# Expert products of a mixture-of-experts block in three rounded passes instead of full fp32 products

## The diff under test

The 24 products of a unit are done in three passes each, on rounded operands. ScalarE rounds each half chunk (128x1024) of expert weights into one of four places (`EXPERT_PLACES = 4`, a place holds the high and the low part of a half), VectorE forms the remainder. ScalarE also rounds the turned rows and the turned hidden activations, and VectorE forms their remainders from PSUM; the two halves of `unit_y` are both moved by ScalarE. TensorE waits for the low part of each half, and a place is free for half t when TensorE has done half t - 4. A slot of the ring is free when both halves of its chunk have been split (`expert_low_split`), no longer when TensorE has used it. Halves are numbered through the unit: 8 to 11 gate, 12 to 15 up, 16 to 19 down in a turn of the loop, and 20 to 23 are the gate of the next turn.

```diff
+        unit_high = arena_round[:, 5120:5120 + D]
+        unit_low, expert_hid_low = arena_round[:, 0:D], arena_round[:, D:D + D_FF]
+        expert_parts = arena_round[:, 10240:10240 + EXPERT_PLACES * 2 * HALF * P]\
+            .rearrange("p (s b n) -> p s b n", s=EXPERT_PLACES, b=2)
...
+        def expert_high_act(act, t, i=None):
+            n = MOE_FIRST + t // 2
+            seen = 16 * (n // RING + 1)
+            act.wait_ge(loaded[n % RING], seen if i is None else i * (16 * UNIT_CHUNKS // RING) + seen)
+            if t >= EXPERT_PLACES:
+                used = t - EXPERT_PLACES
+                act.wait_ge(*(streamed.at("expert half", used) if i is None else streamed.at("expert half", used, i=i)))
+            nc.scalar.activation(expert_parts[:, t % EXPERT_PLACES, 0, :], expert_half(t), ACT.Copy).then_inc(expert_high_split, 1)
...
+        def expert_low_dve(dve, t, i=None):
+            high, low = expert_parts[:, t % EXPERT_PLACES, 0, :], expert_parts[:, t % EXPERT_PLACES, 1, :]
+            dve.wait_ge(expert_high_split, t + 1 if i is None else i * UNIT_HALVES + t + 1)
+            nc.vector.tensor_tensor(low, expert_half(t), high.bitcast(F32), ALU.subtract).then_inc(expert_low_split, 1)
...
                 for j in range(UNIT_CHUNKS):
                     n = MOE_FIRST + 4 + j
-                    if j >= RING:
-                        sp.wait_ge(*streamed.at("chunk", n - RING, i=i))
-                    else:
-                        sp.wait_ge(*streamed.at("chunk", n + UNIT_CHUNKS - RING, i=i - 1))
+                    sp.wait_ge(expert_low_split, i * UNIT_HALVES + 2 * (4 + j - RING) + 2)
                     load(n, expert_chunk(next_ if j < 4 else this, j))
...
+            def expert_product(bank, t, o, i, high, low, start, stop):
+                if o == 0:
+                    pe.wait_ge(expert_low_split, t + 1 if i is None else i * UNIT_HALVES + t + 1)
+                chunks.step(4)
+                w = expert_parts[:, t % EXPERT_PLACES, :, o * 512:(o + 1) * 512]
+                pe.matmul(ps[:, bank, :], high, w[:, 0, :], start=start, stop=False)
+                pe.matmul(ps[:, bank, :], high, w[:, 1, :], start=False, stop=False)
+                return pe.matmul(ps[:, bank, :], low, w[:, 0, :], start=False, stop=stop)
...
+            for t in range(EXPERT_PLACES):
+                expert_high_act(act, t)
             move_rows("first rows", 0)
...
             with repeated(act, UNITS - 1, signals["act"]) as i:
+                for t in range(12, 15):
+                    expert_high_act(act, t, i)
                 act.wait_ge(*streamed.at("moe", "gate", i=i))
                 act.wait_ge(*fused.at("moe", "hid", i=i - 1))
                 nc.scalar.activation(tmp[:, 0, :], ps[:, 0, :], ACT.Silu).then_inc(*gated.on("moe"))
+                expert_high_act(act, 15, i)
                 act.wait_ge(*turned.at("moe", "hid", i=i))
                 move_hidden("moe", "hid_t")
-                act.wait_ge(*turned.at("moe", "rows", 0, i=i))
-                move_rows("moe", "rows")
-                act.wait_ge(*streamed.at("moe", "down", 0, i=i))
+                for t in range(16, 19):
+                    expert_high_act(act, t, i)
+                move_rows_of(i)
+                for t in range(19, 23):
+                    expert_high_act(act, t, i)
+                act.wait_ge(*streamed.at("moe", "down", i=i))
                 act.wait_ge(rows_stored, i * 16 + 16 * 4)
                 move_y("moe", "y")
+                expert_high_act(act, 23, i)
...
             with repeated(dve, UNITS - 1, signals["dve"]) as i:
+                for t in range(12, 16):
+                    expert_low_dve(dve, t, i)
+                dve.wait_ge(*act_moved.at("moe", "hid_t", i=i))
+                low_hidden("moe", "hid_t")
+                for t in range(16, 19):
+                    expert_low_dve(dve, t, i)
                 dve.wait_ge(*gated.at("moe", i=i))
                 dve.wait_ge(*streamed.at("moe", "up", i=i))
                 hidden(R["w"][:, bass.ds(i + 1, 1)], "moe", "hid")
-                dve.wait_ge(*turned.at("moe", "rows", 1, i=i))
-                move_rows("moe", "rows")
-                dve.wait_ge(*streamed.at("moe", "down", 1, i=i))
-                dve.wait_ge(rows_stored, i * 16 + 16 * 4)
-                move_y("moe", "y")
+                low_rows("moe", "rows", i=i)
+                for t in range(19, 24):
+                    expert_low_dve(dve, t, i)
```

More of the change, by code:

```diff
@@ L40 @@
 HALF = 8
+EXPERT_PLACES = 4
 SPLITS = 3
@@ L56 @@
 UNIT_CHUNKS = 3 * D * D_FF // (P * CHUNK)
+UNIT_HALVES = 2 * UNIT_CHUNKS
 TOP = 2
@@ L2037, in _ @@
                 n = MOE_FIRST + j
-                sp.wait_ge(*streamed.at("chunk", n - RING))
+                if n - RING < MOE_FIRST:
+                    sp.wait_ge(*streamed.at("chunk", n - RING))
+                else:
+                    sp.wait_ge(expert_low_split, 2 * (j - RING) + 2)
                 load(n, expert_chunk(first, j))
@@ L2042, in _ @@
                 n = MOE_FIRST + 4 + j
-                sp.wait_ge(*(streamed.at("chunk", n - RING, i=0) if j >= RING else streamed.at("chunk", n - RING)))
+                sp.wait_ge(expert_low_split, 2 * (4 + j - RING) + 2)
                 load(n, expert_chunk(second if j < 4 else first, j))
@@ L2067, in _ @@
                     sp.wait_ge(low_split, SPLIT_HALVES * layer[0] + 2 * (last - OUT2_FIRST[layer[0]]) + 2)
-                elif last < after - 2:
-                    sp.wait_ge(*streamed.at("chunk", last - (UNITS - 2) * UNIT_CHUNKS))
+                elif last < after:
+                    sp.wait_ge(expert_low_split, 2 * (last - MOE_FIRST) + 2)
                 else:
@@ L2112, in store_unit @@
             def store_unit(u, moved):
-                for m in moved:
-                    pool.wait_ge(*m)
+                pool.wait_ge(*moved)
                 nc.gpsimd.dma_start(y_rows[u * P:(u + 1) * P, :], unit_y).then_inc(rows_stored, 16)
@@ L2312, in turn_hidden, with down @@
                 mm.then_inc(*turned.on(*key))
-            def down(i, *key):
+            def down(t0, i, *key):
                 for k in range(4):
                     for half in range(2):
-                        w = take(pe, i, count=4)
-                        mm = pe.matmul(ps[:, 5 + half, :], hid_t[:, k, :], w, start=(k == 0), stop=(k == 3))
-                        if k == 3:
-                            mm.then_inc(*streamed.on(*key, half, also=chunk_end()))
-                        elif chunk_end():
-                            mm.then_inc(*streamed.on(*chunk_end()))
+                        mm = expert_product(5 + half, t0 + k, half, i, expert_hid_high[:, k * P:(k + 1) * P],
+                                            expert_hid_low[:, k * P:(k + 1) * P], k == 0, k == 3)
+                    mm.then_inc(*streamed.on(*(("last half", k) if i is None else ("expert half", t0 + k)),
+                                             also=key if k == 3 else None))
             assert chunks.block == MOE_FIRST * BLOCKS
@@ L2531, in move_hidden @@
             def move_hidden(*key):
-                nc.scalar.activation(hid_t.rearrange("p a b -> p (a b)"), ps[:, 4, :], ACT.Copy).then_inc(*act_moved.on(*key))
+                nc.scalar.activation(expert_hid_high, ps[:, 4, :], ACT.Copy).then_inc(*act_moved.on(*key))
             def move_y(*key):
-                nc.scalar.activation(unit_y[:, 0:512], ps[:, 5, :], ACT.Copy).then_inc(*act_moved.on(*key))
-            act.wait_ge(*turned.at("first rows", 0, 0))
+                for part in range(2):
+                    nc.scalar.activation(unit_y[:, part * 512:(part + 1) * 512], ps[:, 5 + part, :], ACT.Copy)\
+                        .then_inc(*act_moved.on(*key, part))
@@ L2538, in _ @@
+            for t in range(EXPERT_PLACES):
+                expert_high_act(act, t)
             move_rows("first rows", 0)
+            for t in range(4, 7):
+                expert_high_act(act, t)
             act.wait_ge(*streamed.at("moe", "first gate"))
             nc.scalar.activation(tmp[:, 0, :], ps[:, 0, :], ACT.Silu).then_inc(*gated.on("moe", "first"))
-            act.wait_ge(*turned.at("first rows", 1, 0))
+            for t in range(7, 11):
+                expert_high_act(act, t)
@@ L2882, in hidden @@
                                                op0=ALU.mult, op1=ALU.mult).then_inc(*fused.on(*key))
-            def move_y(*key):
-                nc.vector.tensor_copy(unit_y[:, 512:1024], ps[:, 6, :]).then_inc(*dve_moved.on(*key))
-            dve.wait_ge(*turned.at("first rows", 0, 1))
-            move_rows("first rows", 0)
+            for t in range(EXPERT_PLACES):
+                expert_low_dve(dve, t)
+            low_rows("first rows", 0)
             def gains(l, kind, name, which, plus):
@@ L2897, in _ @@
             then(nc.vector.tensor_tensor(cols[:, 8:16], cols[:, 8:16], pc("g_final", 0, 8), ALU.mult), "gains of two norms")
+            for t in range(4, 11):
```

(1 more changed line is left out.)

91 lines of the change are left out of this document (50 added, 41 removed).

## The program it belongs to

```python
def _hierarchical_moe(h, w_rg, b_rg, w_re, b_re, w_gate, w_up, w_down):
    t = h.reshape(b * s, d)                       # 512 tokens, d = 1024
    ...                                           # each token picks 1 group of 4, then 2 of its 4 experts
    for g in range(g_n):
        a = jnp.einsum('td,edf->tef', t, w_gate[g])     # 1024 -> 512
        u = jnp.einsum('td,edf->tef', t, w_up[g])       # 1024 -> 512
        hid = jax.nn.silu(a) * u * combine[:, g, :, None]
        out = out + jnp.einsum('tef,efd->td', hid, w_down[g])   # 512 -> 1024
```

## The kernel as it stood

| | us |
|---|---|
| median of 3 runs | 3509.24 (3505.22 to 3510.32) |
| the profiled execution's own time | 3501.65 |
| its span (first to last instruction) | 3499.8 |
| TensorE busy in it | 3262.0 (93%) |
| first expert product starts (L2303) | 876.6 |
| last expert result moved (L2885) | 1402.54 |

### One profiled run, no edit

One profiled execution on the slowest core, in us unless ns is written; L12 is line 12 of the kernel. 1 busy time (PEld: TensorE's weight loads), 2 busy tenths in 40 slices (PEclk: granted clock), 3 DMA queues, 4 the chain that ended last, 5 costly groups with the idle time before them and its releaser, 6 DMA issues.

```text
span 3499.8 us, 33256 instructions
## 1 busy us (share of the span) xinstructions
PE 3262.0 (93%) x12218; PEld 2077.1 (59%) x12218; DVE 1395.9 (40%) x1983; ACT 916.1 (26%) x1591; POOL 734.7 (21%) x444
## 2 busy tenths in 40 slices
PE   7999989997999999799899989999989999889997
PEld 6554454443444444455555768888864655558886
DVE  3567765353000000407678461111142567641113
ACT  4220130201101010203456332222131246532322
POOL 3120020000000000101235412323210033434442
PEclk9999999998999999899999999999999999989999
DMA  4125605151898888310111111112102101112221
GB/s 186 48 96 220 233 17 199 65 185 76 289 328 321 325 322 315 112 59 25 28 36 38 61 37 60 60 60 72 60 37 80 37 22 43 51 60 96 96 89 56
DMA packets 68407, 402.13 MB, mean 115 GB/s; under 512 B 8736, under 2 KB 10144, under 8 KB 26320
## 3 DMA queue, kind: packets, MB, share of 16 engines
q1 hardware_dynamic: 58752, 364.16, 29.5%
q0 software_dynamic: 9552, 36.64, 2.7%
HBM read 369.04 MB, written 16.25 MB: 110 GB/s over the span
## 4 chain that ended last, share of the span: by engine, by line
PE 79%; DVE 9%; DMA 4%; issue 4%; ACT 2%; POOL 1%; DVEq 0%; SPq 0%; ACTq 0%; POOLq 0%
PE ps L663 11%; PE ps L1700 9%; PE ps L1702 9%; PE ps L1701 9%; PE ps L781 8%; PE ps L2303 7%; PE ps L1232 6%; DMA ring<-in_stream 4%; DVE work L485 3%; PE ps L2318 3%; PE ps L1218 3%; PE ps L1197 2%; PE ps L692 1%; PE ps L2206 1%; PE ps L1736 1%
## 5 line engine op out<-in xcount | busy, mean ns | idle before, releaser
L1701 PE MATMUL ps<-arena_round 128*128 128x512 f32 (+1 forms) x1584 | 541.3, 354 | 0.0
L2146 POOL TENSOR_TENSOR arena_round<-ring,arena_round 128x1024 fp32r<-128x1024 f32 x148 | 355.5, 2404 | 716.3 <-ACT arena_round L1954 716.0
L1700 PE MATMUL ps<-h_round,arena_round 128*128 128x512 f32 (+1 forms) x1056 | 378.8, 359 | 13.1 <-DVE arena_round L597 12.9
L2303 PE MATMUL ps<-ring,arena 128*128 128x512 f32 x736 | 332.3, 600 | 11.6 <-DMA ring<-in_stream 9.0
L1702 PE MATMUL ps<-h_round,arena_round 128*128 128x512 f32 (+1 forms) x1056 | 335.8, 360 | 0.0
L663 PE MATMUL ps<-h,ring 128*128 128x512 f32 (+1 forms) x928 | 331.0, 519 | 4.4 <-DVE mods L828 3.3
L1701 PEld LDWEIGHTS ps<-arena_round 128*128 128x128 f32 x1584 | 298.7, 189 | 44.2
L1232 PE MATMUL ps<-work,arena 128*128 128x512 f32 (+1 forms) x560 | 272.7, 574 | 14.1 <-ACT work L1285 13.9
L663 PEld LDWEIGHTS ps<-h,ring 128*128 128x128 f32 x928 | 176.1, 190 | 159.8 <-issue 151.7
L1700 PE MATMUL ps<-arena_round 128*128 128x512 f32 x720 | 258.9, 360 | 8.5 <-DVE h_round L1869 4.5
L1218 PE MATMUL ps<-arena_round 128*128 128x512 f32 (+2 forms) x504 | 247.0, 563 | 6.3 <-ACT arena_round L1260 6.3
(11 more groups left out here) (322 smaller groups left out, 4458.4 us busy)
## 6 DMA issues: line engine op xcount, KB each, us to landing
ring<-in_stream SPq DMA_DIRECT2D x324, 1024.0 KB, 4.9
y_rows<-arena POOLq DMA_DIRECT2D x23, 512.0 KB, 8.0
arena<-arena SPq DMA_DIRECT2D x72, 96.0 KB, 2.2
arena<-arena SPq DMA_DIRECT2D x24, 192.0 KB, 3.0
x<-in_xT SPq DMA_DIRECT2D x4, 512.0 KB, 5.9
h_rows<-arena POOLq DMA_DIRECT2D x4, 512.0 KB, 3.7
arena<-in_trig POOLq DMA_DIRECT2D x2, 1024.0 KB, 5.6
arena<-arena SPq DMA_DIRECT2D x16, 128.0 KB, 2.4
```

The lines of the kernel that those rows point to most:

```text
L1700: pe.matmul(ps[:, banks[pi], 0:cn], wh, high[:, c0:c0 + cn], start=start, stop=False)
L1701: pe.matmul(ps[:, banks[pi], 0:cn], wh, low[:, c0:c0 + cn], start=False, stop=False)
L2146: nc.gpsimd.tensor_tensor(w_low[:, s, :], ring[:, c % RING, a:a + HALF * P], w_high[:, s, :].bitcast(F32), ALU.subtract).then_inc(low_spli ...
L2303: mm = pe.matmul(ps[:, bank, :], unit_h[:, k, :], w, start=(k == 0), stop=(k == KT - 1))
```

## A guess before measuring

TensorE was taken to bound the experts' loop, DMA close behind. 21.8 units x (22.73 - 21.2) us plus 4 us of head start gave 37 us: 3472 us from 3509.24 us, own bounds 3452 to 3493 us, range 3415 to 3512 us.

## Timing with the edit

New time over old: 0.994, so faster.

| | before | changed |
|---|---|---|
| median, us | 3508.02 (6 runs, 3505.22 to 3513.83) | 3490.19 (6 runs, 3476.57 to 3492.76) |
| profiled execution's own time | 3501.65 | 3492.76 |
| its span | 3499.8 | 3490.9 |

The ratio is 0.994, 95% interval 0.9923 to 0.9958: faster by 18 us, clear of the 0.2% that can be told from no change, and just inside the forecast's own bounds (3452 to 3493 us); but the forecast, 37 us less, was twice what came. The profiled execution lay 2.6 us over the changed kernel's median, the one of before 6.4 us under its own of these six runs, so the two spans differ by 8.9 us only. What follows accounts for these 8.9 us; where the other 9 us between the medians come from, no trace shows.

The account below looks back on a forecast made before the run.

Parts of the forecast that it names:

- TensorE's term: Experts' loop: three passes cost 0.68 us a product instead of 0.859 us, so TensorE needs 17.6 us a unit.
- VectorE and ScalarE: Splitting work per unit: 16.3 us on ScalarE and 17.5 us on VectorE, neither the bound alone at a period over 18 us.
- The DMA engines' term: Experts' loop: engines busy 20.25 us a unit, unchanged by the edit; no shorter period with packets taking as long as now.
- the first rival: DMA and ring give more than taken, the three engines set the pace: period 17.7 to 20.2 us; chance 0.20.
- The ring's term: Experts' three slots: landing, splitting, next issue take 8.3 to 9.9 us a round; with held slots 20.2 to 21.0 us a unit.
- a third of the held slots counts: Three chunks held 3.6 us longer a unit; a third counts if each pause hits one slot in three: 1.2 us.
- the value taken: Period of a unit in the experts' loop: 21.2 us, with 20.3 to 22.2 us about it; chance 0.55.
- The start and the end: Around the experts' loop: seventh chunk issued at 889 us, giving 4 us of head start; the end much as now.
- The head start: Before the loop: four halves split ahead of the rows let the seventh chunk load 3.6 us earlier, taken as 4 us.
- much as now: End of the experts: a chunk is held for 3.6 us and a last half computed, about as before the change.
- The clock: Rival in the experts' loop: TensorE's pauses lower its clock; at 14 us low a unit, 24.6 us and 3546 us; chance 0.04.
- Its own signs: Expected changed profile: period 21.2 us, landing median 5.5 to 6.5 us, DMA share 0.93 or more, clock 1.00 in the loop.

## Looking back

### Why the prediction was half right

The direction, the stage and the mechanism held; the size was double.

- **TensorE's term** was right. In the timeline above, 12 steps from 1112.19 to 1114.93 us are 0.228 us each, and with five or six slots a unit takes 17.73 us against 17.6 us worked out from the earlier trace rows.
- **VectorE and ScalarE** cost what was said (1.224 and 1.058 us), a little less in a row (three splits in 3.48 us), and in the six-slot window they are 91% and 86% busy beside a TensorE at 100%: hidden, narrowly.
- **The DMA engines' term** was wrong. It said that with packets as long as now no period under 20.25 us is possible. The packets do not stay as long: with the same bytes a unit keeps the engines "busy" for 20.3 us at three slots and for 17.7 us at six. Yet with six slots and the old products, where TensorE takes 21.9 us, they are again busy for 20.1 us. A weight packet of 8 KB took 0.31 us in the median in all of these runs, but 0.367 us on average with three slots, as before the change (0.366 us), and 0.321 us with six: the share of packets over 0.5 us fell from 8.7% to 1.7%. So the busy share counts time that the same bytes need not take, and it is not a cost that can be divided by the period; what the long packets wait for stays open. In this kernel the error did not set the time, but it was the reason against the first rival, whose periods the deeper rings then reached.
- **The ring's term** is the one that was mis-sized. The rule that a third of the held slots counts was good: 2 x (6.8 + 3.6) + 1.2 = 22.0 us, and 22.22 us was measured, just over the forecast's slow bound of 22.2 us. What failed is the landing, which was let lie between 4.7 and 6.3 us, and with it "the value taken", 21.2 us, which leans on the DMA share of 0.96; the share stayed at 0.91. In the loop's middle the landing was 6.66 us on average (6.8 us in the median), the next issue cost 0.18 us that the sum left out, and the held time was 3.8 us against the 3.6 us said: 2 x (6.66 + 3.6 + 0.18) + 3.8 / 3 = 22.1 us. Gather and store were to fill the pauses; the ring's loads that had over 0.4 MB of their packets beside them took 7.3 us on average, those that had next to none 6.2 us, and before the change 7.2 and 5.8 us. A period 1.0 us longer, over 21.8 units, is 22 us of the 28 us that are missing between the forecast's 37 us and the 8.9 us of the two spans.
- **The start and the end.** The head start arrived in the ring: the seventh chunk was issued at 889.43 us, as worked out (889 us), 3.2 us ahead of the earlier trace rows, and the experts' last chunk landed at 1381.80 us, 14.0 us earlier than before (1395.80 us): 3.2 us and 10.8 us for the units between. TensorE had nothing of the 3.2 us at first. Its first expert product started at 878.2 us, 1.6 us later than before, then it stood for 3.1 us ahead of the second gate (before 1.4 us), and the first turn's Silu came at 902.3 us, before at 901.9 us. In that pause ScalarE's rounding of the rows ended at 892.60 us, VectorE's splits of four weight halves at 892.65 us, and behind them VectorE did the hidden product and the rows' two remainders until 894.51 us; which of these a better order would save was not shown. The end is where the prediction's "much as now" failed. From the last landing to the last result moved, before took 7.4 us and the changed kernel 14.9 us: the last hidden activations wait behind two moves of y and the last half's split, and only then can the last down start. Both pauses, the first and the last of the slow steps behind the second, and a window over the second and what follows, of the changed kernel:

```profile
894.98 0.79 PE L2333 MATMUL ps<-arena_round 128*128 128x512 f32 x1 [3.12 <-DVE arena_round L2931]
...
1386.98 0.80 PE L2333 MATMUL ps<-arena_round 128*128 128x512 f32 x1 [3.62 <-DVE arena_round L2935]
1387.57 0.63 PE L2334 MATMUL ps<-arena_round 128*128 128x512 f32 x1
...
1393.11 0.41 PE L2335 MATMUL ps<-arena_round 128*128 128x512 f32 x1
```

```profile
1380.00:1396.00 16.00, 10.92 (x35) 8.10 (x34) 6.44 (x7) 4.81 (x7) 0.56 (x1) 0.79 0.70 262
```

  Of the 14.0 us, 6.5 us were left when the last result was moved; the other 2.4 us of the spans' 8.9 us lie behind the experts. Counted from the last Silu, the end took 3.8 us more: 1402.54 + 0.69 - 1379.3 = 23.9 us before, 1395.63 + 1.08 - 1369.0 = 27.7 us now.
- **The clock**, the third rival, took no hold in the loop (1.00). It fell to 0.50, the 1.2 GHz level, behind the two pauses, from 895 to 898 us and from 1387 to 1391 us. Behind the second one 13 steps from 1387.57 to 1393.11 us were 0.426 us each instead of 0.228 us, so this cost 2.6 us there, as an estimate from these rows. The run with one pass shows that in the loop even 0.57 costs nothing where another resource sets the pace.
- **Its own signs**: "a share under 0.9 with TensorE waiting makes the ring the bound". The share was 0.91, just over, and the ring was the bound all the same. The other two signs, a share of 0.93 or more and a landing of 5.5 to 6.5 us, both missed, and the landing's 6.8 us pointed the right way. The busy share was the wrong quantity to draw a sign from; the landing time and ScalarE's wait for the ring were the right ones.
- **Luck** had a part in the time. The two spans differ by 8.9 us, less than the 16 us of the forecast's slow bound; the medians' 18 us lie just inside it.

### What to carry to other kernels

Price a ring as a round (landing, hold, next issue) over its slots, with the landing that the same queue shows under load, and take work that can stand elsewhere out from between the parts of one slot. Do not read a DMA busy share near 0.9 as a full pipe: try one more slot, or smaller loads with a release each, since here 329 GB/s at a share of 0.91 became 379 GB/s with a fourth slot, 407 GB/s with six, and 371 GB/s with half loads in the same memory. And where two limits stand side by side, measure them together: 22 us and 18 us apart became 115 us as a pair. Last, price the end of a loop too: here it took back 7.5 us of the 14.0 us that the loads had gained.

### What the runs showed that was not expected

The DMA engines moved 407 GB/s over 360 us with six slots, and 412 to 414 GB/s in the windows from 1000 to 1280 us. The page "DMA: Bandwidth & Descriptors" of the Trainium skill, section Bandwidth, lets some 358 GB/s bind between HBM (the device memory) and SBUF (the core's own), and lists 425 GB/s for a 16 MB transfer while the pair's other core is idle. The second is nearer to what this case, on one core, shows. A window with six slots and the products' three passes:

```profile
1200.00:1280.00 80.00, 80.00 (x381) 66.39 (x380) 73.74 (x73) 68.58 (x81) 6.12 (x8) 1.00 1.01 414
```

Whether that is their limit stays open, since TensorE was 100% busy beside it. The second surprise is how little half a load saves: 0.5 MB landed in 4.8 us in the median at a DMA share of 0.68 and in 6.6 us at 0.99, 1 MB in 4.7 us at the least and in 6.8 us in the median at 0.91.
